# Norm halves from PSUM, an earlier first projection, and narrower bias loads in a streaming encoder layer

## The diff under test

Halves: the f16 high half is now a second multiplication that reads PSUM, in place of a cast of the f32 product. Order: for the first norm, VectorE makes the halves of tile 0 ahead of the scaling of tile 1, and TensorE does the projection of tile 0 in two halves of the contraction, the first of them ahead of the transposes of tile 1. Bias: a load brings only the last (qt + 1) * 128 of the 512 columns.

```diff
             norm_transposes("mix", 0)
-            for t in range(NT):
+            for g in range(2):
+                drained(pe, "Tmix", 0, g)
+            first, first_done = open_group(pe, ("z", 0, 0))
+            for h in range(2):
+                pe.wait_ge(w_split, h + 1)
+                for k in range(4 * h, 4 * h + 4):
+                    for a, b in PASSES:
+                        mm = pe.matmul(first, hT[:, a, k, 0:P], w16[0][:, b, k, :],
+                                       start=(k == 0 and a + b == 0), stop=(k == KT - 1 and a == 1))
+                if h == 0:
+                    norm_transposes("mix", 1)
+            mm.then_inc(first_done, 1)
+            for t in range(1, NT):
                 if t + 1 < NT:
                     norm_transposes("mix", t + 1)
                 project_normed(0, hT, "z", "mix", t)
...
             def load_bias(n):
-                h = n % AH
-                pool.dma_start(bias_ring[:, n % BSLOTS, :], bias_p[h]).then_inc(bias_s_[n % BSLOTS], 16)
+                h, c = n % AH, 512 - (n // AH + 1) * P
+                pool.dma_start(bias_ring[:, n % BSLOTS, c:512], bias_p[h, :, c:512]).then_inc(bias_s_[n % BSLOTS], 16)
...
+            def norm_scaled(name, t):
+                dve.wait_ge(nrm[name][0], t + 1)
+                link(dve, dve.reciprocal(nrm_rs[:, t % 2, :], nrm_rs[:, t % 2, :]), dve_step)
+                dve.tensor_scalar(xn[:, t % 2, :], NORMS[name][2](t), nrm_rs[:, t % 2, :], None, ALU.mult)\
+                   .then_inc(nrm[name][1], 1)
+
+            def norm_halves(name, t):
+                gi, _, _, dst = NORMS[name]
+                for g in range(2):
+                    ps, free = full(dve, "T" + name, t, g)
+                    if t:
+                        drained(dve, "T" + name, t - 1, g)
+                    h = er[:, g, :].rearrange("p (a b) -> p a b", a=4)
+                    f, c = slice(4 * g, 4 * g + 4), slice(t * P, (t + 1) * P)
+                    turned = ps.rearrange("p (a b) -> p a b", a=4)
+                    gain = gc_sb[:, gi, f].unsqueeze(2).to_broadcast([P, 4, P])
+                    dve.tensor_tensor(h, turned, gain, ALU.mult).then_inc(dve_step, 1)
+                    count[id(dve_step)] += 1
+                    link(dve, dve.tensor_tensor(dst[:, 0, f, c], turned, gain, ALU.mult), dve_step)
+                    dve.tensor_tensor(dst[:, 1, f, c], h, dst[:, 0, f, c], ALU.subtract).then_inc(free, 1)
+
             def norm_step(name, t):
-                gi, n, src, dst = NORMS[name]
-                if t < n:
-                    ...
+                if name == "mix" and t == 1:
+                    norm_halves(name, 0)
+                    norm_scaled(name, 1)
+                    return
+                if t < NORMS[name][1]:
+                    norm_scaled(name, t)
                 if t:
-                    for g in range(2):
-                        ...
-                        link(dve, dve.tensor_tensor(h, ps.rearrange("p (a b) -> p a b", a=4),
-                                                    gc_sb[:, gi, f].unsqueeze(2).to_broadcast([P, 4, P]), ALU.mult),
-                             dve_step)
-                        link(dve, dve.tensor_copy(dst[:, 0, f, c], h), dve_step)
-                        dve.tensor_tensor(dst[:, 1, f, c], h, dst[:, 0, f, c], ALU.subtract).then_inc(free, 1)
+                    norm_halves(name, t - 1)
```

More of the change, by code:

```diff
@@ L1362, in _ @@
             dve.sem_inc(c_in, 16)
-            def norm_step(name, t):
-                gi, n, src, dst = NORMS[name]
-                if t < n:
[L1367 to L1370, removed]
-                if t:
-                    for g in range(2):
[L1373 to L1377, removed]
-                        link(dve, dve.tensor_tensor(h, ps.rearrange("p (a b) -> p a b", a=4),
-                                                    gc_sb[:, gi, f].unsqueeze(2).to_broadcast([P, 4, P]), ALU.mult),
-                             dve_step)
-                        link(dve, dve.tensor_copy(dst[:, 0, f, c], h), dve_step)
-                        dve.tensor_tensor(dst[:, 1, f, c], h, dst[:, 0, f, c], ALU.subtract).then_inc(free, 1)
```

## The program it belongs to

```python
def rmsnorm(x, g):
    xf = x.astype(jnp.float32)
    y = xf * lax.rsqrt(jnp.mean(xf * xf, axis=-1, keepdims=True) + EPS)
    return (y * g.astype(jnp.float32)).astype(x.dtype)

z = rmsnorm(x, g_mix) @ w_in                       # part 1: band attention and gated linear attention
scores = einsum('bnqhd,bnkhd->bnhqk', qc, k_band) * (dh ** -0.5) + bias[None, None]
...
x = x + cross_attend(rmsnorm(x, g_cross), ...)     # part 2: attention into 256 memory tokens
m = rmsnorm(mem, g_mem)
...
x = x + peer_ffn(rmsnorm(x, g_ffn), ...)           # part 3: 16384 single-neuron experts, top 16 of 8 heads
```

## The kernel as it stood

| what | before |
|---|---|
| median of 3 runs | 2443.99 us (2443.92 to 2448.05) |
| profiled execution: time, span | 2441.93 us, 2440.1 us |
| busy share of PE, DVE, ACT, POOL | 94%, 57%, 43%, 34% |
| chain that ended last: PE, DMA, DVE, ACT | 70%, 12%, 9%, 5% |
| casts L1381: count, shortest, median, longest | 34; 426, 427, 4046 ns |
| bias loads L950: count, size, median from issue to landing, longest | 32, 256 KB, 3.1 us, 14.1 us |

### One profiled run, no edit

The page is one execution under the profiler, slowest core; times in us unless marked ns, Lnnn a source line. Parts: engine busy times, 40 slices in busy tenths (PEclk is TensorE's granted clock), DMA queues, the critical chain, the costliest instruction groups (busy, mean ns, idle before and its releaser), DMA issues.

```text
span 2440.1 us, 36425 instructions
## 1 busy us (share of the span) xinstructions
PE 2302.7 (94%) x14820; PEld 1388.6 (57%) x14820; DVE 1395.7 (57%) x2536; ACT 1043.3 (43%) x1345; POOL 828.7 (34%) x509
## 2 busy tenths in 40 slices
PE   6998768997979799999999999999999999999999
PEld 3445444444647577777777777777644444344444
DVE  5425468374358996648585753010057767776764
ACT  5546524443423234455665656444233323233332
POOL 2422322220212133332323232333255666565400
PEclk9999869999989899999999999999999999999999
DMA  5331357325122033446465656734488887788863
GB/s 183 108 108 52 121 189 258 119 81 201 61 69 70 10 127 129 138 135 212 131 202 161 202 156 204 251 127 136 140 308 321 327 317 290 276 332 330 344 239 132
DMA packets 200551, 445.06 MB, mean 182 GB/s; under 512 B 18417, under 2 KB 83970, under 8 KB 192194
## 3 DMA queue, kind: packets, MB, share of 16 engines
q1 hardware_dynamic: 168562, 326.26, 39.0%
q0 software_dynamic: 31824, 116.48, 12.9%
HBM read 358.40 MB, written 84.02 MB: 181 GB/s over the span
## 4 chain that ended last, share of the span: by engine, by line
PE 70%; DMA 12%; DVE 9%; ACT 5%; issue 3%; SPq 1%; POOL 0%; DVEq 0%; ACTq 0%
PE banks L775 27%; PE banks L815 19%; PE banks L384 13%; DMA arena<-u_t 6%; DMA arena<-g_dram 4%; PE banks L749 2%; PE banks L426 2%; ACT arena L1322 2%; ACT arena L1311 1%; PE banks L796 1%; DMA arena<-mv_c 1%; DVE arena L1830 1%; DVE arena L1812 1%; DVE arena L1709 1%; ACT arena L1108 1%
## 5 line engine op out<-in xcount | busy, mean ns | idle before, releaser
L775 PE MATMUL banks<-arena 128*128 128x320 f16 x6144 | 841.9, 300 | 14.4 <-issue 13.6
L775 PEld LDWEIGHTS banks<-arena 128*128 128x128 f16 x6144 | 599.3, 98 | 247.2 <-issue 15.0
L815 PE MATMUL banks<-arena 128*128 128x512 f16 x3072 | 666.4, 381 | 6.6 <-DVE arena L1819 5.8
L1027 POOL TENSOR_TENSOR arena<-arena 128x1024 f16<-128x1024 f32 x128 | 288.1, 2251 | 670.5 <-ACT arena L1314 670.5
L815 PEld LDWEIGHTS banks<-arena 128*128 128x128 f16 x3072 | 300.7, 98 | 372.2 <-DVE arena L1819 6.8
L384 PE MATMUL banks<-arena 128*128 128x512 f16 x1440 | 314.8, 381 | 1.6 <-issue 1.6
L923 POOL TENSOR_TENSOR arena<-arena 128x2048 f16<-128x2048 f32 x40 | 163.2, 4084 | 402.6 <-ACT arena L1065 402.3
L1812 DVE TENSOR_TENSOR arena<-arena 128x512 f32<-128x512 f32 x128 | 88.0, 688 | 340.4 <-DMA arena<-g_dram 340.2
L1330 ACT ACTIVATE arena<-arena 128x1024 f16<-128x1024 f32 x128 | 134.7, 1052 | 306.9 <-DMA arena<-v_t 216.3
L384 PEld LDWEIGHTS banks<-arena 128*128 128x128 f16 x1440 | 141.0, 98 | 170.8 <-issue 4.7
L1305 ACT ACTIVATE arena<-banks 128x640 f32<-128x640 f32 x128 | 90.1, 704 | 323.1 <-PE banks L775 323.1
(11 more groups left out here) (225 smaller groups left out, 2132.7 us busy)
## 6 DMA issues: line engine op xcount, KB each, us to landing
arena<-u_t SPq DMA_DIRECT2D x128, 512.0 KB, 4.0
arena<-v_t SPq DMA_DIRECT2D x128, 512.0 KB, 9.2
g_dram<-arena SPq DMA_DIRECT2D x128, 320.0 KB, 2.4
w_dram<-arena SPq DMA_DIRECT2D x16, 2048.0 KB, 10.1
arena<-w_dram SPq DMA_DIRECT2D x32, 1024.0 KB, 5.0
arena<-g_dram SPq DMA_DIRECT2D x128, 256.0 KB, 9.0
arena<-w_in SPq DMA_DIRECT2D x12, 1024.0 KB, 5.2
arena<-bias_p POOLq DMA_DIRECT2D x32, 256.0 KB, 3.1
```

The lines of the kernel that those rows point to most:

```text
L775: mm = pe.matmul(PS[:, 2 * (n % 2) + i, 0:320], u16[:, n % RING, a, kk, :], b[:, kk, 320 * i:320 * i + 320], start=(kk == 0 and x == 0), s ...
L815: mm = pe.matmul(PS[:, g, :], a16[:, m % YRING, a, t * P:(t + 1) * P], v16[:, m % YRING, b, half * 512:(half + 1) * 512], start=(m == 0 an ...
L1027: pool.tensor_tensor(u16[:, n % RING, 1, :, :].rearrange("p k e -> p (k e)"), ust[:, n % RING, :, :].rearrange("p k e -> p (k e)"), u16[:, ...
```

## On the chip

Change in run time: -0.22%.

| what | before | after |
|---|---|---|
| median of 20 runs each | 2444.94 us | 2440.23 us |
| ratio of times, 95% interval | | 0.9978 (0.9968 to 0.9989) |
| profiled execution: time, span | 2441.93, 2440.1 us | 2440.15, 2438.3 us |

The change makes the kernel 0.22% faster, about 5 us (2.7 to 7.8 by the interval). Forecast were 13.5 us.

A forecast was written before the change was run, and what follows sets the result against it. The prediction took TensorE to pace the stages where the change acts, standing still in three places; gains of 6 + 5 + 2.5 = 13.5 us, carried to the end, gave 2430.5 us, range 2426 to 2437.

The forecast's parts named there:

- The step that failed: Norm ahead of the expert stage: a multiplication of 0.69 us replaces the cast, two stalls of 3.2 go, gaining 5 us.
- The 0.2 us for each group of halves: Norm ahead of the expert stage: four groups "gain" about 0.2 us each, within the 5 us counted there.
- its way to slower: Halves cost 0.3 us more in each of 17 tiles, stalls move to other VectorE instructions: 2449 us, chance of slower 0.03.
- The new order: Start: half of tile 0's projection runs from 16.8 us, tile 1's starts near 26.4 instead of 33.1; 6 us counted.
- A stall was allowed for the scaling alone: Start: the 6 us counted allow that a scaling can still stall behind GpSimd, as one of 3.03 us did.
- The bias term: Bias wait of 5.9 us: narrower loads shorten it by 2.5 us; about 2 MB of keys and values stay ahead.
- the three steps: First tiles' order, norm ahead of the expert stage and bias wait: gains of 6, 5 and 2.5 us.
- the forecast that all of it carries to the end: Later stages start from the three places, so the gains, 13.5 us together, should carry to the kernel's end.

## Afterwards

### Why the prediction was wrong

The prediction forecast 2430.5 us (2426 to 2437) and a gain of 13.5 us; measured were 2440.23 us and about 5 us. The direction was right, the size was not. The main cause: VectorE's subtraction of two SBUF operands, like the cast ahead of it, stands still while GpSimd's weight pass, which reads SBUF too, is running, and the change took away the cast but left the subtraction at the same moment. The stall passed on: the longest subtraction grew from 0.695 to 4.191 us. With the product left in PSUM, so that the subtraction has one operand there, no subtraction takes over 0.692 us and the kernel takes 2430.8 us, 0.51% less than before (0.35 to 0.67) instead of 0.22%.

- **The step that failed**: the cast is replaced by a multiplication that, like the subtraction, takes 0.69 us, so two stalls of 3.2 us go and the norm of the expert stage gains 5 us. The new multiplication, one operand of which lies in PSUM, does take 0.68 us, beside a pass too. But the subtraction's 0.69 had been read where it met no pass: in both stalls the cast ahead of it ended after the pass did (in the first at 699.79 us, the pass at 699.51). Set free, the subtraction met the pass and took 3.24 and 3.83 us. TensorE's wait went from 8.73 to 8.27 us only. The halves alone, without the other two parts, gave a ratio of 1.0001 (0.9987 to 1.0014). The 0.2 us for each group of halves, called a gain but taken off in the sum as a lengthening, was about right: from one group's first multiplication to the next's it is 1.92 us instead of 1.78 where no pass runs. The prediction had also named what happened, stalls that move to other VectorE instructions, but only as its way to slower, at 2449 us and a chance of 0.03; the move came, the loss of 5 us did not.
- **The new order, forecast at 6 us, fell by the same step.** A stall was allowed for the scaling alone. The projection of the first tile did start at 18.21 us instead of 25.07, but the two subtractions of tile 2, of 3.25 and 3.52 us, stopped TensorE for 3.89 us from 33.90. Its granted clock was 1.00 from 30 to 35 us and 0.64 and 0.68 in the next two stretches of five, so part of them ran at the 1.2 GHz level, and 24 matmuls took 8.00 instead of 5.34 us. In the profiled execution the stage came out 1.4 us behind before. The order alone, with the cast kept, gave 1.0000 (0.9985 to 1.0015).
- **The bias term was right in kind and a little small.** Forecast were 2.5 us of a wait of 5.9; the wait fell to 2.3 us, by 3.6. The narrower loads alone gave 0.9984 (0.9970 to 0.9999), 3.9 us of 2444. By the intervals (0.2 to 7.3 us here, 2.7 to 7.8 for the full change) this can be the whole measured gain, but the profiled execution of the full change does not show it: there the attention stage gave 4.0 us back, and behind the norm of the expert stage the kernel lay 1.8 us behind.
- **The sizes nearly held once these stalls were gone.** With the product in PSUM and all three parts, the profiled execution lies ahead of the kernel before by 7.0 us at the end of the first projections (the matmuls of L410 start at 179.8 instead of 186.8 us), by 9.8 in the attention behind the bias wait (L573 at 342.8 instead of 352.6), and by 13.0 behind the norm of the expert stage (L760 at 722.8 instead of 735.8). Between the last two, the lead had shrunk to 7.3 us where that norm's first matmuls start (L749 at 687.7 instead of 695.0), which was not explained. So the three steps gave 7.0, 2.8 and 5.7 us where 6, 2.5 and 5 were forecast, and 2.5 us were lost on the way, against the forecast that all of it carries to the end. The prediction's terms were gains that were there to be had, but not by this edit; that 2430.8 us lies so near 2430.5 is in part luck, as the larger gains and the loss cancel.

The evidence lay in the trace of before. At the first stall ahead of the expert stage, the pass and the subtraction stand thus:

```profile
695.44 4.07 POOL L923 TENSOR_TENSOR arena<-arena 128x2048 f16<-128x2048 f32 x1 [21.62 <-ACT arena L1065]
...
699.83 0.69 DVE L1382 TENSOR_TENSOR arena<-arena 128x512 f16<-128x512 f32 x1
```

The next timeline shows a product of two SBUF operands (L1403), in the head norm, which takes 0.69 us alone and 2.61 beside a GpSimd pass:

```profile
57.77 0.69 DVE L1403 TENSOR_TENSOR arena<-arena 128x512 f32<-128x512 f32 x1
58.49 0.69 DVE L1404 TENSOR_TENSOR arena<-arena 128x512 f32<-128x512 f32 x1
...
60.91 4.09 POOL L923 TENSOR_TENSOR arena<-arena 128x2048 f16<-128x2048 f32 x1 [19.11 <-ACT arena L1065]
62.12 0.69 DVE L1393 TENSOR_REDUCE arena<-arena 128x8 f32<-128x512 f32 x1 [2.93 <-ACT arena L1092]
...
62.94 2.61 DVE L1403 TENSOR_TENSOR arena<-arena 128x512 f32<-128x512 f32 x1
```

The product ends 0.55 us after the pass, as the long subtractions do: it is not slowed in proportion, but held until the pass is over. The reduction (L1393), which has one operand, in SBUF, takes 0.69 us in the middle of the same pass. So not every operation on SBUF is held; casts and scalings with one SBUF operand were (up to 4.17 and 3.52 us), and what sets them apart from the reduction was not tried.

The Trainium skill, in its page "SBUF — State Buffer", section "Who interferes with whom", says: "A DVE instruction with two SBUF inputs contends with a GpSimd instruction that reads SBUF". It adds that one with at most one SBUF input, outside the two-port modes, does not. The traces agree on both: 4.191 us at most for the subtraction of two SBUF operands in the changed kernel, 0.692 us at most with one of them in PSUM, and 0.69 for the reduction.

What stays open: in the profiled execution of the full change the attention stage took 95.5 us from the first matmul of L573 to the last of L608 (lines of the kernel before; 351.6 to 447.1), where the kernel before took 91.5, with a granted clock of 0.74 from 375 to 395 us instead of 1.00. The kernel with the order alone and full bias loads shows the same (95.7 us), the one with narrow loads alone does not (91.6), and neither does the one with all three parts and the product in PSUM (91.6). So the narrow loads are not its cause, and the new order does not always bring it; why the clock fell there was not tried. Each of these is a single execution, and in the six profiled ones the part behind L760 alone took between 1700.7 and 1712.6 us, so a few microseconds of one execution's total cannot be put down to a stage. Where the 5 us of the full change's median lie is therefore argued from the runs with one part each, not shown in its own trace.

### What to carry to other kernels

A stall that a trace shows on one instruction can belong to the moment, not to the instruction: before the gain from removing it is counted, ask what the next instruction will meet at that moment, and look for a row in which the same kind of instruction runs beside the suspected partner. Where VectorE runs beside a GpSimd pass over SBUF, keeping one of an instruction's two operands in PSUM can take it out of the pass's way; here that one operand took the ratio from 0.9978 to 0.9949. A duration is safe to reuse only from a row taken under the same neighbours.

### What the runs showed of the hardware that was not expected

- VectorE's product of two SBUF operands (f32 or f32 with f16) is held by a GpSimd subtraction of 4.1 us until the pass ends, up to 4.43 us for an operation of 0.69. The same with one operand in PSUM took 0.692 at most in 34 cases, 14 of which overlap a pass, and the in-place product in PSUM 0.690. A reduction of 128x512 that reads only SBUF took 0.69 us beside a pass.
- One pause of 3.89 us in a stream of matmuls cost a further 2.66 us at the lower clock (24 matmuls in 8.00 instead of 5.34 us), so 6.55 us in all. Not every pause did: with the new order alone, TensorE paused for 3.06 us ahead of the second projection, the granted clock stayed at 1.00, and the 24 matmuls took 5.34 us.
